# Expert weights and cache pages laid out with 16 KB of consecutive memory in each partition

## What was changed

Each partition of an expert's gate and up slot now holds eight consecutive rows (features 8p to 8p+7 in partition p) in place of rows p, 128+p, and so on; a down slot holds four consecutive rows in the same way. So a partition's 16 KB are consecutive in memory. To match, the gather takes every eighth feature as one block of 128, and the transposes of the activated rows take every fourth. A cache page now fills 32 partitions, every fourth, with four consecutive positions (16 KB) each, in place of 128 partitions with 4 KB each; the loop over the four pages of a slot, run by SP, is written out, so each page number is read from a constant address.

```diff
@@ TensorE: gather, and transposes of the activated rows @@
-                        group(P, T, [(x[:, c * P:(c + 1) * P], pickR[:, j, half * T:(half + 1) * T])
+                        group(P, T, [(x[:, c:D:C], pickR[:, j, half * T:(half + 1) * T])
...
-                    small([((P, f * P, P), tr(atok[:, f * P:(f + 1) * P])) for f in range(FB)])
+                    small([((P, f * P, P), tr(atok[:, f:FE:FB])) for f in range(FB)])
@@ SP: expert loads @@
             def slot(s, n=512):
+                if n is None:
+                    return wring[:, s, :]
                 return wring[:, s, :].rearrange("p (k n) -> p k n", n=n)
...
-                gate = a["moe_w_gate"][l].rearrange("e (k p) n -> e p k n", p=P)
-                up = a["moe_w_up"][l].rearrange("e (k p) n -> e p k n", p=P)
-                down = a["moe_w_down"][l].rearrange("e (k p) n -> e p k n", p=P)
+                gate, up, down = (a[n][l].rearrange("e (p k) n -> e p (k n)", p=P)
+                                  for n in ("moe_w_gate", "moe_w_up", "moe_w_down"))
...
-                            sp.dma_start(slot(slot_, n), src.rearrange("a p k n -> p (a k) n")).then_inc(slot_in[slot_], 16)
+                            sp.dma_start(slot(slot_, None), src.rearrange("a p n -> p (a n)")).then_inc(slot_in[slot_], 16)
@@ SP: cache pages @@
-                with sp.Fori(0, 4) as i:
-                    page = sp.value_load(ptab[0:1, bass.ds(seq * NPG + 4 * k + i, 1)], min_val=0, max_val=POOLN - 1)
+                for i in range(4):
+                    first = seq * NPG + 4 * k + i
+                    page = sp.value_load(ptab[0:1, first:first + 1], min_val=0, max_val=POOLN - 1)
                     sp.wait_ge(sem_, value)
-                    sp.dma_start(wring[:, s, bass.ds(i * D, D)],
-                                 cache[bass.ds(page, 1)].rearrange("a p n -> p (a n)")).then_inc(slot_in[s], 16)
+                    sp.dma_start(wring[i:P:4, s, :],
+                                 cache[bass.ds(page, 1)].rearrange("a (p r) n -> p (a r n)", r=4)).then_inc(slot_in[s], 16)
```

More of the change, by code:

```diff
@@ L1046, in more_sp @@
                     done.add()
-                    w = [a[n][l].rearrange("e (k p) n -> e p k n", p=P) for n in ("moe_w_gate", "moe_w_up", "moe_w_down")]
+                    w = [a[n][l].rearrange(order, p=P) for n, order in (
+                        ("moe_w_gate", "e (p k) n -> e p k n"), ("moe_w_up", "e (p k) n -> e p k n"),
+                        ("moe_w_down", "e (k p) n -> e p k n"))]
                     with turns(sp, NE, {done: 24}) as e:
@@ L1078, in step @@
                     if e < NE:
-                        load(s, gate[e], 0)
-                        load(s + 1, up[e], 0)
+                        load(s, gate[e], 0, None)
+                        load(s + 1, up[e], 0, None)
                         free[s], free[s + 1] = parts(e, False), parts(e, True)
                     if e > 0:
-                        load(s + 2, down[e - 1], 0, D)
+                        load(s + 2, down[e - 1], 0, None)
                         free[s + 2] = result(e - 1)
@@ L1092, in moe_loads @@
                         e = i * 2 + (3 + k)
[L1094 to L1097, removed]
+                        for slot_, src, (sem_, v), per in (
+                                (s, gate[bass.ds(e, 1)], parts(1 + k, False), 8),
+                                (s + 1, up[bass.ds(e, 1)], parts(1 + k, True), 8),
+                                (s + 2, down[bass.ds(e - 1, 1)], result(k), 4)):
                             sp.wait_ge(sem_, i * per + v)
-                            sp.dma_start(slot(slot_, n), src.rearrange("a p k n -> p (a k) n")).then_inc(slot_in[slot_], 16)
+                            sp.dma_start(slot(slot_, None), src.rearrange("a p n -> p (a n)")).then_inc(slot_in[slot_], 16)
                 for e, s in ((13, 3), (14, 0)):
```

## What the kernel has to compute

```python
D_MODEL = 1024; D_EXPERT = 512; N_EXPERTS = 16; TOP_K = 2
PAST_LEN = 1024; PAGE_SIZE = 128; DEC_BATCH = 8        # 8 pages of K and of V a sequence

def moe(h, router_w, router_bias, w_gate, w_up, w_down):
    ...
    a = jax.nn.silu(jnp.einsum('td,edf->tef', t, w_gate)) * jnp.einsum('td,edf->tef', t, w_up)
    a = a * gate.astype(a.dtype)[..., None]
    return jnp.einsum('tef,efd->td', a, w_down).reshape(Bsz, T, D)

# sampled tokens
k_past = cache_k[page_table].reshape(n_seq, past, N_HEADS, 2, HEAD_DIM)
v_past = cache_v[page_table].reshape(n_seq, past, N_HEADS, V_DIM)
s_past = jnp.einsum('bqhcd,bshcd->bhcqs', q, k_past, preferred_element_type=jnp.float32) * scale
w = diff_combine(jnp.concatenate([s_past, s_new], axis=-1), lam).astype(v_new.dtype)
return (jnp.einsum('bhqs,bshe->bqhe', w[..., :P], v_past) + ...)
```

## The kernel as it stood

| | before |
|---|---|
| median of 3 runs | 1339.2 us (1338.21 to 1347.26) |
| profiled execution: span from first to last instruction | 1345.2 us |
| its own time, the longest of the three | 1347.26 us |
| TensorE busy | 1165.5 us (87%) |
| VectorE busy | 827.5 us (62%) |
| ScalarE busy | 558.3 us (41%) |
| mean granted TensorE clock | 0.912 of full speed |
| DMA | 355.40 MB, mean 264 GB/s |
| DMA packets | 143713 |
| expert gate / up / down loads | 32 each, 2048 KB, 9.4 / 10.2 / 9.7 us from issue to landing |
| key / value page loads | 64 each, 512 KB, 5.0 / 5.2 us from issue to landing |

### One profiled run, no edit

One profiled execution on the slowest core, in us unless ns is written; L12 is line 12 of the kernel. 1 busy time (PEld: TensorE's weight loads), 2 busy tenths in 40 slices (PEclk: granted clock), 3 DMA queues, 4 the chain that ended last, 5 costly groups with the idle time before them and its releaser, 6 DMA issues.

```text
span 1345.2 us, 19545 instructions
## 1 busy us (share of the span) xinstructions
PE 1165.5 (87%) x7298; PEld 962.8 (72%) x7298; DVE 827.5 (62%) x1046; ACT 558.3 (41%) x687; POOL 25.8 (2%) x31
## 2 busy tenths in 40 slices
PE   4697879999999998989966657678799999999975
PEld 2595747888888887788743334366588888888874
DVE  1437277756566663667768989643876556565455
ACT  1332226655555551554221221242565555555321
POOL 2000000100000000000000000000010000000000
PEclk9898879999999999988877777778899999999988
DMA  9939451999999969653779999936349999999400
GB/s 329 387 120 370 139 182 62 372 343 343 330 342 333 339 219 363 228 186 110 248 285 335 358 334 354 350 143 235 111 147 362 341 336 330 343 330 341 154 2 32
DMA packets 143713, 355.40 MB, mean 264 GB/s; under 512 B 4706, under 2 KB 4899, under 8 KB 143652
## 3 DMA queue, kind: packets, MB, share of 16 engines
q1 hardware_dynamic: 142388, 350.98, 73.3%
q0 software_dynamic: 1264, 3.59, 0.8%
HBM read 351.28 MB, written 3.28 MB: 264 GB/s over the span
## 4 chain that ended last, share of the span: by engine, by line
PE 69%; DVE 15%; SPq 6%; DMA 3%; issue 3%; ACT 3%; DVEq 0%; ACTq 0%
PE gu L655 25%; PE pj L674 17%; PE pj L415 15%; PE gu L484 3%; DVE reg L2035 3%; DVE wring L2032 3%; PE tb L449 2%; PE pj L517 2%; PE tb L446 2%; SPq L1124 2%; SPq L1126 2%; DMA wring<-in_ada_w 2%; DMA wring<-in_a_w_in 1%; SPq L998 1%; PE pj L879 1%
## 5 line engine op out<-in xcount | busy, mean ns | idle before, releaser
L1861 DVE TENSOR_TENSOR wlo<-wring,whi 128x2048 fp32r<-128x2048 f32 x128 | 289.9, 2288 | 100.5 <-ACT whi L1348 100.4
L1348 ACT ACTIVATE whi<-wring 128x2048 fp32r<-128x2048 f32 x128 | 244.4, 1916 | 132.5 <-PE gu L655 131.8
L674 PEld LDWEIGHTS pj<-tokB,wring 128*128 128x128 f32 x2048 | 233.4, 192 | 3.4 <-issue 0.7
L674 PE MATMUL pj<-tokB,wring 128*128 128x128 f32 x2048 | 234.0, 275 | 0.0
L1237 ACT ACTIVATE reg<-pj 128x264 f32<-128x264 f32 (+2 forms) x149 | 73.6, 498 | 303.8 <-PE pj L674 145.1
L655 PE MATMUL gu<-whi,xhi 128*128 128x512 f32 x480 | 192.4, 401 | 0.0
L655 PE MATMUL gu<-wlo,xhi 128*128 128x512 f32 x480 | 189.6, 395 | 0.0
L655 PE MATMUL gu<-whi,xlo 128*128 128x512 f32 x480 | 189.5, 395 | 0.0
L655 PEld LDWEIGHTS gu<-whi,xlo 128*128 128x128 f32 x480 | 90.5, 189 | 21.4
L655 PEld LDWEIGHTS gu<-wlo,xhi 128*128 128x128 f32 x480 | 90.6, 189 | 20.0
L655 PEld LDWEIGHTS gu<-whi,xhi 128*128 128x128 f32 x480 | 90.6, 189 | 19.9
(11 more groups left out here) (347 smaller groups left out, 1837.2 us busy)
## 6 DMA issues: line engine op xcount, KB each, us to landing
wring<-in_moe_w_gate SPq DMA_DIRECT2D x32, 2048.0 KB, 9.4
wring<-in_moe_w_up SPq DMA_DIRECT2D x32, 2048.0 KB, 10.2
wring<-in_moe_w_down SPq DMA_DIRECT2D x32, 2048.0 KB, 9.7
wring<-in_ada_w SPq DMA_DIRECT2D x24, 2048.0 KB, 13.6
wring<-in_cache_k SPq DMA_DIRECT2D x64, 512.0 KB, 5.0
wring<-in_cache_v SPq DMA_DIRECT2D x64, 512.0 KB, 5.2
wring<-in_a_w_in SPq DMA_DIRECT2D x4, 2048.0 KB, 19.9
wring<-in_a_w_out SPq DMA_DIRECT2D x2, 2048.0 KB, 16.9
```

The costliest lines, as they stand in the source:

```text
L674: m = pe.matmul(bank[:, i * P:(i + 1) * P], w[:, k, f * P:(f + 1) * P], aT[:, k, :], start=(k == 0), stop=(k == FB - 1))
L1348: act.activation(whi[q], quarter(wring, q, s), ACT.Copy).then_inc(hi_ready, 1)
L1861: dve.tensor_tensor(quarter(wlo, q, s), quarter(wring, q, s), whi[q].bitcast(F32), ALU.subtract).then_inc(lo_ready, 1)
```

## Expected

TensorE was taken to bound the expert stage, SP's page loop and transfers, then VectorE, the cache stage. About nothing from experts and 6 us from the cache stage took 1339 to 1333 us, range 1312 to 1349 us.

## Measured

Run time went up by 0.96%.

| | before | after |
|---|---|---|
| median | 1339.2 us (1338.21 to 1347.26, 5 runs) | 1353.86 us (1352.29 to 1357.97, 5 runs) |
| ratio | | 1.0096, 95% interval 1.0069 to 1.0124 |
| span of the profiled execution | 1345.2 us | 1356.2 us (its own time 1357.97) |
| TensorE / VectorE / ScalarE busy | 1165.5 / 827.5 / 558.3 us | 1186.0 / 827.3 / 558.8 us |
| mean granted TensorE clock | 0.912 | 0.916 |

The change makes the kernel about 1% slower, 13 us by the ratio and 14.7 us by the medians; the ratio is taken over all executions and need not be the quotient of the medians. Of the 19 executions of the kernel before that the ratios of the experiments compare with, one slow one (1418.45 us at a mean granted clock of 0.797) is left out of them. TensorE alone is clearly busy for longer: 20.5 us, with the same number of instructions (7298 matmuls in both).

What follows compares the result with a forecast made beforehand.

Steps and rivals of the forecast that it cites:

- The strided reads of the gather and of the four transposes add little: Expert stage: strided reads of the gather and transposes cost little, as transposes are 0.44 us of an expert's 18.71 us.
- The expert stage would return nothing: Expert stage: TensorE alone limits, busy 40.00 of 40.00 us; quicker transfers wait for its slots, so about nothing comes back.
- The cache stage would give 5 to 6 us: Cache stage before 760 us: written-out page reads and 16 KB rows about 10% faster shrink some 56 us by 5 to 6.
- nearly equal limits: Cache stage before 760 us: SP's loop holds 51 us of the chain; DMA engines are 0.94 busy at 330 GB/s.
- From 760 to 780 us VectorE was busy: Cache stage from 760 us: VectorE, busy 19.58 of 20.00 us with key products and sums, limits; quicker pages bring nothing.
- The strongest way to the other side: 16 KB rows or 32-partition pages 10% slower: an expert's transfers take 19.96 us, 32 experts add 40 us, to 1379 us.

## Looking back

### Why the prediction was wrong

The prediction said 1333 us, in a range of 1312 to 1349; 1353.86 us were measured. The main cause is the gather, the matmuls with one-hot matrices that collect the experts' tokens. It now reads every eighth feature as the stationary operand, which is loaded into TensorE ahead of each matmul. These weight loads take 338 ns in place of 188, and since they set the pace there, each layer's gather takes 23 us in place of 13 to 14. With that line alone undone, the changed kernel took 1336.15 us, 0.32% less than the kernel before; with that line alone put into the kernel before, it took 1361.9 us, 1.62% more. The two give 17 and 22 us for the gather, and the traces 19.7.

- "The strided reads of the gather and of the four transposes add little." This is the step that failed. The prediction priced both by the transposes, 0.44 us of an expert's 18.71, and never read the gather's own rows. Of the transposes it was right: they went to 0.48 us, 1.3 us in 32 experts. But the gather has 96 matmuls a layer, back to back and with a load each; before the change the chain of waits held all 96 in the second layer and 72 in the first. Its time was 13 to 14 us a layer, so loads that come half as often could cost more than all that the forecast hoped to win. This term was put at about nothing and measured 17 to 22 us.
- The expert stage would return nothing. This held: matmuls of 11.13 and 7.14 us an expert in both traces. The DMA engines' share fell from 0.97 to 0.89 at about the same rate (337 and 338 GB/s), while TensorE was busy all the time, so quicker packets bought nothing there.
- The cache stage would give 5 to 6 us. The size is about right: with the old pages put back the changed kernel took 1360.83 us, 0.53% or 7 us more by the ratios, although their intervals overlap; with the gather undone and the rest of the change kept it was 0.32% or 4 us faster than the kernel before. The way there was only in part the one forecast, so some of this is luck. The forecast took SP's page loop and the transfers for nearly equal limits, at 330 GB/s and 0.94 of the DMA engines' time, and its 5 to 6 us were a tenth of the 56 us of both, if the loop was written out and 16 KB rows moved 10% faster. But with the loop alone written out and pages still in 4 KB rows, the same 16 pages were issued in 17.81 us against 24.98, and 398 GB/s arrived against 346; with 16 KB rows it was 396. So the loop was the limit, the transfers had room, and a gain from longer rows is not shown. That kernel took 1337.26 us, a gain of 0.29% that is not clear of nothing. From 760 to 780 us VectorE was busy 19.58 of 20 us before the change and 19.55 after, as forecast.
- The strongest way to the other side was named as slower transfers with 16 KB rows, at 1379 us. In the expert stage they were not slower, 8.6 to 9.2 us from issue to landing against 9.4 to 10.2; the pages on 32 partitions took 5.5 and 5.9 us against 5.0 and 5.2, but pages on 128 partitions with only the loop written out took 5.7 and 6.6. The kernel ended on that side by a way that the prediction had dismissed in one sentence.

What the trace supports on the mechanism: with blocks read at four different strides, loads at strides of 1 and 2 elements of 4 bytes took 0.19 to 0.20 us, and at 4 and 8 elements 0.33 to 0.34. The Trainium skill, "Advanced Engine Details and Errata", section "SBUF Cachelines", says that the memory has lines of 16 bytes and needs at least two hits on a line for full speed. The measured step agrees: at stride 2 two elements share 16 bytes, from stride 4 on none do. "SBUF — State Buffer", also of the Trainium skill, section "Door 1: The DMA port swizzle", adds that one can stride freely up to 4 elements of fp32; the measurement differs, 0.33 us at stride 4, and it decides.

### What to carry to other kernels

A new layout of the weights in memory has to be paid for where the other operand is brought into the same order: find that instruction, count it, and read its own rows before calling its strided read small. On TensorE a stationary operand of 4-byte elements could here be read at a stride of 2 without loss, but not at 4 or 8, so a layout that interleaves two rows and not eight would be the first to consider (not tried here). And where SP issues many transfers of half a megabyte, its own loop can be the limit, as from 700 to 750 us here: writing it out raised the rate from 346 to 398 GB/s with nothing else changed. In the whole kernel that came to 0.29%, which its executions do not set apart from nothing (0.994 to 1.0002).

### What the runs showed of the hardware that was not expected

- TensorE's load of a 128x128 stationary block in the rounded 4-byte format: 188 ns at stride 1 and 0.19 to 0.20 us at stride 2, one every 0.12 us; 0.33 us at stride 4 and 0.34 at stride 8, one every 0.23 to 0.25 us. Loads longer than their spacing overlap, so the spacing is what counts.
- At a stride of 8 the loads came equally often at both levels of the granted clock, 14 in 3 us at 0.50 (1.2 GHz) and at 1.00 (2.4 GHz). At a stride of 1 they came 15 in 3 us at 0.50 and 26 at 1.00.
- The transposes' loads, plain 4-byte floats at a stride of 4, grew too, from 142 to 208 ns, but an expert has four of them: 0.44 to 0.48 us on its chain.
- A page of 512 KB laid on 32 partitions with 16 KB rows took SP longer to issue than one on 128 partitions with 4 KB rows: 16 pages in 20.64 against 17.81 us, both with the loop written out.
- With 16 KB rows the DMA engines moved the experts' 338 GB/s in 0.89 of their time, with rows of 2 and 4 KB 337 GB/s in 0.97.
